# Narrower weight tiles and hidden chunks in the expert stage of a two-block kernel

## What was changed

A chunk is 512 hidden columns instead of 1024, so there are four per expert instead of two. A tile of gate or up is 512 rows by 512 columns instead of 256 by 1024: still 1 MB and 12 matmuls, now all into one bank, with rows of 2 KB in HBM instead of 4 KB. Silu and the multiplication by the up product work on 128 x 512, four times per expert instead of twice on 128 x 1024. The transposes of chunk c follow chunk c+1 as a whole; those of the last chunk come before the fifth tile of the down product. The preparation of the next expert's inputs begins before the third tile of the down product instead of the fifth. Down tiles are as before.

```diff
-WIDE_CHUNK = 2 * BANK
...
     if at < 16:
-        w = m.ins[("expert_w_gate", "expert_w_up")[at % 8 // 4]][0][x]
-        r = at % 4 * 2 * P
-        return feature_tile(w[r:r + 2 * P, :], at // 8 * WIDE_CHUNK, WIDE_CHUNK), 2
+        w = m.ins[("expert_w_gate", "expert_w_up")[at % 4 // 2]][0][x]
+        r = at % 2 * BANK
+        return feature_tile(w[r:r + BANK, :], at // 4 * BANK, BANK), 4
...
 def expert_order(part):
     for x in range(NE):
-        for c in range(FF // WIDE_CHUNK):
+        for c in range(FF // BANK):
             for n in range(2):
-                for r in range(4):
-                    if r == 3:
-                        part("hidden" if n else "gate", x, c)
-                    part("weight", x, 8 * c + 4 * n + r + CUTS)
-                    if c and not n and r in (1, 2):
-                        part("turn", x, r - 1)
+                for r in range(2):
+                    part("weight", x, 4 * c + 2 * n + r + CUTS)
+            part("hidden", x, c)
+            if c:
+                part("turn", x, c - 1)
         for c in range(8):
-            if c in (1, 2):
-                part("turn", x, c + 1)
-            if c == 4:
+            if c == 2:
                 if x + 1 < NE:
                     part("inputs", x + 1, 0)
                 if x + 2 < NE:
                     part("gather", x + 2, 0)
-            if c == 5 and x + 1 < NE:
+            if c == 3 and x + 1 < NE:
                 part("inputs_low", x + 1, 0)
+            if c == 4:
+                part("turn", x, 3)
             part("weight", x, 16 + c + CUTS)
         part("out", x, 0)
...
 def pe_experts(m, pe):
     for x in range(NE):
         i = x % 2
-        for c in range(FF // WIDE_CHUNK):
+        for c in range(FF // BANK):
             for n in range(2):
-                b = 2 * n
-                pe.claim(b, 2)
-                for r in range(4):
-                    t = EXPERT_TILES * x + 8 * c + 4 * n + r
-                    w = m.expert_w[t % CUTS].rearrange("p (k n) -> p k n", k=2)
+                b = 2 * (c % 2) + n
+                pe.claim(b)
+                for r in range(2):
+                    t = EXPERT_TILES * x + 4 * c + 2 * n + r
+                    w = m.expert_w[t % CUTS].rearrange("p (k n) -> p k n", k=4)
                     pe.wait_ge(*at(f"expert_low_{low_lane(t)}", t))
                     pe.wait_ge(*at("inputs_low", x))
-                    for half in range(2):
-                        mm = products(pe, m.bank(b + half), [(m.xsT[i][:, 2 * r + k, :],
-                                                              w[:, k, half * BANK:(half + 1) * BANK])
-                                                             for k in range(2)], first=(r == 0), last=(r == 3))
-                    mm.then_inc(*pe.done("expert_mm", t))
-                    if c and not n and r in (1, 2):
-                        pe_turn_hidden(m, pe, x, r - 1)
-                pe.hold(b, 2, "hidden" if n else "hidden_gate", x, c)
+                    products(pe, m.bank(b), [(m.xsT[i][:, 4 * r + k, :], w[:, k, :]) for k in range(4)],
+                             first=(r == 0), last=(r == 1)).then_inc(*pe.done("expert_mm", t))
+                pe.hold(b, 1, "hidden" if n else "hidden_gate", x, c)
+            if c:
+                pe_turn_hidden(m, pe, x, c - 1)
         pe.claim(6, 2)
         for c in range(8):
-            if c in (1, 2):
-                pe_turn_hidden(m, pe, x, c + 1)
-            if c == 4 and x + 1 < NE:
+            if c == 2 and x + 1 < NE:
                 pe_inputs(m, pe, x + 1)
+            if c == 4:
+                pe_turn_hidden(m, pe, x, 3)
...
 # ScalarE
-        if kind == "gate":
+        if kind == "hidden":
+            b = 2 * (c % 2)
             if x:
-                act.wait_ge(*at("hidden_turned", x - 1, 2 * c + 1))
-            act.wait_ge(*at("expert_mm", EXPERT_TILES * x + 8 * c + 3))
-            act.e.activation(m.hid[:, c * WIDE_CHUNK:(c + 1) * WIDE_CHUNK], m.bank(0, WIDE_CHUNK), ACT.Silu
+                act.wait_ge(*at("hidden_turned", x - 1, 3))
+            act.wait_ge(*at("expert_mm", EXPERT_TILES * x + 4 * c + 1))
+            act.e.activation(m.hid[:, c * BANK:(c + 1) * BANK], m.bank(b), ACT.Silu
                              ).then_inc(*act.done("hidden_gate", x, c))
...
 # VectorE
         if kind == "hidden":
-            cols = slice(c * WIDE_CHUNK, (c + 1) * WIDE_CHUNK)
+            cols = slice(c * BANK, (c + 1) * BANK)
             dve.wait_ge(*at("hidden_gate", x, c))
-            dve.wait_ge(*at("expert_mm", EXPERT_TILES * x + 8 * c + 7))
-            dve.e.tensor_tensor(m.hid[:, cols], m.hid[:, cols], m.bank(2, WIDE_CHUNK), ALU.mult
+            dve.wait_ge(*at("expert_mm", EXPERT_TILES * x + 4 * c + 3))
+            dve.e.tensor_tensor(m.hid[:, cols], m.hid[:, cols], m.bank(2 * (c % 2) + 1), ALU.mult
                                 ).then_inc(*dve.done("hidden", x, c))
```

More of the change, by code:

```diff
@@ L1582, in pe_turn_hidden @@
     pe.claim(b)
-    pe.wait_ge(*m.at("hidden", x, c // 2))
+    pe.wait_ge(*m.at("hidden", x, c))
     turns(pe, m, [(m.bank(b)[:, k * P:(k + 1) * P], m.hid[:, (4 * c + k) * P:(4 * c + k + 1) * P]) for k in range(4)]
```

## What the kernel has to compute

```python
NE, CAP, FF, D = 16, 128, 2048, 1024
def moe_expert_choice(h, router_w, w_gate, w_up, w_down):
    cap = CAPACITY_FACTOR * T // N_EXPERTS                       # 128 tokens per expert
    aff = jax.nn.softmax((h @ router_w).astype(jnp.float32), axis=-1)
    gate, idx = lax.top_k(jnp.swapaxes(aff, 1, 2), cap)
    xs = h[bidx, idx]
    hid = jax.nn.silu(jnp.einsum('becd,edf->becf', xs, w_gate)) * jnp.einsum('becd,edf->becf', xs, w_up)
    ye = jnp.einsum('becf,efd->becd', hid, w_down) * gate[..., None].astype(h.dtype)
    return jnp.zeros_like(h).at[bidx, idx].add(ye)
```

## The kernel as it stood

| what | value |
|---|---|
| median of 3 runs | 3961.36 us (3957.52 to 3962.64) |
| the profiled execution's own time | 3961.36 us |
| its span | 3959.9 us |
| TensorE busy | 3571.6 us (90%) |
| VectorE busy | 2104.1 us (53%) |
| ScalarE busy | 1564.9 us (40%) |
| GpSimd busy | 568.0 us (14%) |
| moved by DMA | 567.44 MB, mean 143 GB/s |

### One profiled run, no edit

How to read it: one execution, slowest core, us unless ns; L and a number is a source line. 1 busy time by engine, 2 the same in 40 slices (tenths; PEclk the granted TensorE clock), 3 DMA queues, 4 the chain that set the end, 5 groups by cost and what they waited for, 6 DMA issues and landing times. The chain is left out here.

```text
span 3959.9 us, 38023 instructions
## 1 busy us (share of the span) xinstructions
PE 3571.6 (90%) x16034; PEld 2697.3 (68%) x16034; DVE 2104.1 (53%) x2179; ACT 1564.9 (40%) x1521; POOL 568.0 (14%) x278
## 2 busy tenths in 40 slices
PE   6999889999996699999999997686798899999997
PEld 2476664358852588787878875664687787787786
DVE  1055543231223888888888886547784332232342
ACT  2011111221101577777777775336673221121221
POOL 0020110000000142333423332013000000010010
PEclk8999999999998799999999998888899999999998
DMA  5100003102132699999999997200101111111111
GB/s 198 53 22 11 17 6 122 64 28 76 52 130 88 240 372 377 371 377 373 370 377 374 377 367 270 69 27 0 43 1 43 42 50 43 48 48 47 45 48 64
DMA packets 250634, 567.44 MB, mean 143 GB/s; under 512 B 14829, under 2 KB 115169, under 8 KB 250465
## 3 DMA queue, kind: packets, MB, share of 16 engines
q1 hardware_dynamic: 245856, 548.24, 37.5%
q0 software_dynamic: 4608, 16.78, 1.6%
HBM read 539.81 MB, written 25.17 MB: 143 GB/s over the span
## 5 line engine op out<-in xcount | busy, mean ns | idle before, releaser
L1541 DVE TENSOR_TENSOR expert_w_low<-arena,expert_w_high 128x2048 fp32r<-128x2048 f32 x336 | 848.5, 2565 | 153.2 <-ACT expert_w_high L1534 153.2
L1534 ACT ACTIVATE expert_w_high<-arena 128x2048 fp32r<-128x2048 f32 x384 | 732.6, 1917 | 300.4 <-PE psum L408 257.8
L408 PE MATMUL psum<-expert_w_high,xsT_high 128*128 128x512 f32 x1024 | 404.1, 395 | 7.4 <-DVE xsT_low L1704 7.4
L408 PE MATMUL psum<-expert_w_low,xsT_high 128*128 128x512 f32 x1024 | 399.7, 390 | 0.0
L408 PE MATMUL psum<-expert_w_high,xsT_low 128*128 128x512 f32 x1024 | 399.4, 390 | 0.0
L2598 DVE TENSOR_TENSOR ffn_w_low<-arena,ffn_w_high 128x1024 fp32r<-128x1024 f32 x72 | 88.2, 1226 | 533.2 <-ACT ffn_w_high L2592 533.2
L421 PE MATMUL psum<-ident,arena 128*128 128x128 f32 (+2 forms) x1328 | 192.2, 284 | 150.1 <-DVE arena L1460 37.7
L1541 POOL TENSOR_TENSOR expert_w_low<-arena,expert_w_high 128x2048 fp32r<-128x2048 f32 x48 | 227.6, 4742 | 617.7 <-ACT expert_w_high L1534 617.7
L408 PE MATMUL psum<-h3T_high,ffn_w_high 128*128 128x512 f32 x768 | 301.7, 393 | 13.7 <-DVE arena L2697 7.3
L408 PE MATMUL psum<-h3T_high,ffn_w_low 128*128 128x512 f32 x768 | 300.9, 392 | 0.0
L408 PE MATMUL psum<-h3T_low,ffn_w_high 128*128 128x512 f32 x768 | 300.7, 392 | 0.0
(11 more groups left out here) (335 smaller groups left out, 6350.6 us busy)
## 6 DMA issues: line engine op xcount, KB each, us to landing
arena<-in_expert_w_gate SPq DMA_DIRECT2D x128, 1024.0 KB, 7.3
arena<-in_expert_w_up SPq DMA_DIRECT2D x128, 1024.0 KB, 7.3
arena<-in_expert_w_down SPq DMA_DIRECT2D x128, 1024.0 KB, 7.9
arena<-in_ada_w SPq DMA_DIRECT2D x12, 2048.0 KB, 10.5
arena<-in_w_up SPq DMA_DIRECT2D x48, 512.0 KB, 3.8
arena<-in_w_in SPq DMA_DIRECT2D x44, 512.0 KB, 3.9
arena<-in_w_down SPq DMA_DIRECT2D x24, 512.0 KB, 3.8
arena<-in_x SPq DMA_DIRECT2D x4, 1024.0 KB, 16.0
```

Of the source, the lines that this page charges most:

```text
L408: mm = pe.e.matmul(out, x, y, start=(first and n == 0 and k == 0), stop=(last and n == len(pairs) - 1 and k == 2))
L1534: act.e.activation(m.expert_w[n % CUTS].high, m.staged[n % 8], ACT.Copy).then_inc(*act.done("expert_high", n))
L1541: lane.e.tensor_tensor(m.expert_w[n % CUTS].low, m.staged[n % 8], m.expert_w[n % CUTS].high.bitcast(F32), ALU.subtract).then_inc(*lane.don ...
```

## Timing with the edit

Run time went up by 1.8%.

The changed kernel takes 4033.12 us (median of four, 4031.71 to 4033.74) against 3961.9 us for the kernel before (four, 3957.52 to 3962.64): 1.8% slower, ratio 1.0181 with a 95% interval of 1.0164 to 1.0199. The forecast was 3937 us.

The account below looks back on a forecast made before the run. The prediction took TensorE to bound the expert stage at 70.1 us per expert. Its terms, -27 (hidden-chunk wait) - 1 (GpSimd wait) + 3 (new waits) = -25 us, gave 3937 us, range 3925 to 3972.

Parts of the forecast that it names:

- the bound of the expert stage: Expert stage, about 1,115 of 3,960 us: TensorE is busy 156.55 of 160 us at full clock, 70.1 us per expert.
- the 1.7 us wait for the second hidden chunk: TensorE waiting in each expert for VectorE to write the second hidden chunk before its transposes: goes, 16 x 1.7 = 27 us.
- a wait of about 0.3 us for GpSimd: TensorE waiting up to 0.3 us per expert for GpSimd's low part: should shrink, at most 4 us, counted as 1.
- the transfers would just keep up: DMA queue with 2 KB gate and up rows: 375 GB/s must become 384, and the transfers just manage it.
- the new waits from the earlier inputs: Down phase, next inputs two tiles earlier, just ahead of the GpSimd tile and last hidden cut: 0.2 us per expert, 3 us.
- VectorE's operations to be off the path: ScalarE and VectorE, busy 119 and 140 of 160 us, get more, smaller operations, with no cost to the time.
- The rival named beforehand: DMA in the expert stage: 2 KB rows make transfers set 72.3 us per expert, 35 us more, 3996 us; slower 0.18.
- a DMA share of 0.98: DMA queue's share at 375 GB/s before the change; the rival needs it to be the ceiling already.
- The rival's 5%: DMA time over an expert: 2 KB packets at about 86 ns, 8% more per byte, make 5% more, 68.7 x 1.05.

## Looking back

### Why the prediction was wrong

**The main cause.** The kernel became 71 us slower (4033.12 against 3961.9 us) because of the order of work in the down phase, and not because of the narrower tiles. The change begins the next expert's inputs two tiles earlier and transposes the last hidden chunk later. On VectorE the low part of the inputs then stands directly ahead of the low part of the last hidden chunk, and it starts 0.36 us after GpSimd has begun its 4.9 us cut of tile 23, the expert's last down tile. It takes 5.58 us instead of 1.21, and TensorE stands still for 4.8 us in each expert that has a successor, then runs ten matmuls at half clock. With the old placement put back and the narrow tiles kept, the kernel took 3928.42 us; with GpSimd's operation on that tile shortened from 2048 to 64 columns (the other low parts left out) and the order left as changed, 3936.90 us. With only the inputs' low part moved behind the hidden low part, the 4.8 us wait was gone and the kernel took 3966.40 us. So the order on VectorE and GpSimd's operation beside it make the wait together.

The Trainium skill, "SBUF — State Buffer", section "Who interferes with whom", says that a VectorE instruction with two SBUF inputs contends with a GpSimd instruction that reads SBUF, and that one with at most one SBUF input, outside VectorE's 2-port modes, does not. The traces agree on both counts: the operation on two SBUF tiles took 5.58 and 4.97 us beside GpSimd's cut against 1.21 us alone, and the one on PSUM and one SBUF tile took 0.69 us beside it.

**What the prediction got right.** It took TensorE to be the bound of the expert stage at 70.1 us per expert; in the kernel before, the scatters of two successive experts (GpSimd's transfer that adds an expert's output to the tokens) are 70.2 us apart. It said that the 1.7 us wait for the second hidden chunk would go, 27 us in all, and some of a wait of about 0.3 us for GpSimd, at most 4 us more. The first is gone. With the narrow tiles kept and the order in the down phase put back, the kernel is 30.0 us faster than the kernel before run beside it (3928.42 against 3958.42 us), at 68.2 us per expert; that is near the 25 us forecast, but for a kernel that does not begin the next inputs early. The wait for GpSimd was one of weight loads alone; it is still there in that kernel (3.9 us in 15 waits against 4.1 in 16) and cost nothing that shows. It said that the transfers would just keep up; at 383 GB/s, with TensorE busy for all of 160 us, they did.

**The step that failed.** The prediction estimated the new waits from the earlier inputs at 0.2 us per expert, 3 us in all. It named the right place, the inputs "just ahead of the GpSimd tile and the last hidden cut", but it gave no working for the 0.2 us, and no term for a VectorE operation that lasts longer beside GpSimd's cut. It also took VectorE's operations to be off the path. The measured loss is 4.8 us of waiting plus 2 us at half clock: an expert takes 75.1 us in the changed kernel (from one scatter to the next) against 68.2 us with the old placement, 6.9 us more, and 15 experts with a successor make 104 us; the two kernels differ by 104.7 us. From the kernel before, -30 + 105 = +75 us, where +71 were measured; the kernel before itself took 3961.9 us in one set of executions and 3958.42 in the other.

The hold stood in the trace of the kernel before, in VectorE's cuts of weights, which also read two SBUF tiles (1330 to 2400 us, min/median/max ns):

```profile
L1541 DVE TENSOR_TENSOR expert_w_low<-arena,expert_w_high x320: 2270/2278/5467, 1330.3 to 2399.5; 128x2048 fp32r<-128x2048 f32 x160
```

Of these 320, the 274 clear of GpSimd's cuts took at most 2.29 us, and 45 of the 46 that overlapped one took longer, up to 5.47 us. The mean over the kernel is 2565 ns. A mean above the median, and a maximum above twice it, say that some of them are held.

**The half clock** was no part of the sum. After 4.8 us without a matmul the granted clock was 0.50 (1.2 GHz) for ten matmuls, 0.43 us apart instead of 0.227, about 2 us. The 1.7 us waits of the kernel before left it at 1.00. The Trainium skill, "TensorE: Matmul & The Clock Gate", section "Part 1: The HAM clock gate (the "warmup" mystery)", has TensorE run at one of two clocks by how busy it has been lately. The trace agrees as far as it goes: 1.00 in the steady stretches of the kernel before, 0.50 for the ten matmuls behind the wait.

**The rival named beforehand** was wrong too. It had the 2 KB rows make the transfers the pace, at 3996 us, if a DMA share of 0.98 were the ceiling. So the chance of 0.18 that had been given to a slower kernel came true by another way. The changed kernel with 4 KB rows (and so with other parts of the weights in its tiles) took 4031.84 us, the same as with 2 KB rows. The rows cost the DMA queue 4% more time per byte. The rival's 5% came close by luck, as it does not follow from its own figures: 86 ns for 2048 bytes are 42.0 ps per byte, 2% and not 8% above the 41.2 beside it, and 68.7 x 1.05 is 72.1 us, not 72.3. A share of 0.98 was no ceiling: with the old placement 1.04 was reached at 383 GB/s, and the queue had stood at 103.9% early in the kernel before. And in the changed kernel the loads still waited for free buffers, 755 us in 299 waits.

**What stays open.** With only the inputs' low part moved behind the hidden low part, the long wait vanished and yet the kernel took 3966.40 us, 38 us more than with the old placement. Its trace has waits of TensorE for GpSimd's cuts, 22.5 us in 29 of them, and 34.7 us on the weight loads. The trace shows part of the way: the inputs' low part is still held, for 4.97 us, and VectorE falls behind. It begins an expert's output 7.1 us after the last down matmul instead of 5.1, so the scatter and GpSimd's cut of tile 7 of the next expert behind it come later, and that cut ends 21.2 us after that matmul instead of 19.2. TensorE's stops come to 1.9 us per expert (0.33 for tile 23, 0.32 at the next expert's first matmul, 1.25 for tile 7), where an expert takes 2.7 us longer (70.9 against 68.2); the rest is not accounted for, and no run tested this chain. There GpSimd's scatter lasts 7.78 us right ahead of its cut of tile 7, against 3.37 us in the changed kernel; but it also lasts 7.78 us in the fastest kernel, so what sets its length was not tried.

### What to carry to other kernels

When two operations swap places on an engine, ask what runs beside each of them on the engine next door: here an operation with two SBUF inputs on VectorE took 5.58 us instead of 1.21 beside GpSimd's 4.9 us operation, and everything queued behind it paid. Put what TensorE waits for ahead of what it does not need until the next stage, and price a TensorE stall together with the matmuls at half clock that may follow it: 2 us behind stalls of 4.8 us here, none behind stalls of 1.7 us. Busy time does not show a hold, but the spread of one operation's lengths does (2.28 us in the median and 5.47 us at most, in the kernel before).

### What was not expected of the hardware

- A VectorE subtraction of two SBUF tiles (128x1024) that started 0.36 us after a GpSimd operation on SBUF lasted until 1.09 us after that ended: 5.58 us against 1.21 us. It is shown as busy for all of it. GpSimd's operation took 4.86 us there, and 4.60 to 4.64 us for tiles 7 and 15.
- A VectorE operation with one of its inputs in PSUM ran beside the same GpSimd operation in 0.69 us.
- The DMA engines' share reached 1.04 at 383 GB/s over 160 us. With two thirds of the bytes in rows of 2 KB, the queue took 4% more time per byte than with all in rows of 4 KB, in otherwise equal kernels.
